# Down products two steps behind, down weights split one step later, in the FFN blocks of a three-layer kernel

### What is the reference?

```python
def swiglu(h, w_gate, w_up, w_down):                     # layers 0 and 1
    return (jax.nn.silu(h @ w_gate) * (h @ w_up)) @ w_down

def conv_ffn(x, g, w_up, dw_w, dw_b, w_down):            # layer 2
    h = causal_depthwise_conv(rms_norm_2(x, g) @ w_up, dw_w, dw_b)
    gate, up = h[..., :D_FF_2], h[..., D_FF_2:]
    return (jax.nn.silu(gate) * up) @ w_down

def first_block(x, ...):
    for i in range(2):
        x = x + (pool_mixer(...) if i == 0 else mla(...))
        x = x + swiglu(rms_norm(x, norm_ffn[i]), ffn_w_gate[i], ffn_w_up[i], ffn_w_down[i])
    return rms_norm(x, norm_final)

def second_block(x, mem, ...):
    x = x + mixers(...) @ w_out
    x = x + memory_cross_attention(x, mem, ...)
    return rms_norm_2(x + conv_ffn(x, ...), final_norm_g)
```

### What was edited?

On TensorE, `up(1)` and `up(2)` now come before `down(0)`, and from there `down(j - 2)` follows `up(j)`; the last three down products stay behind `up(21)`. On ScalarE, step j makes the high part of the down weights of step j + 1 instead of j + 2. On VectorE, in layers 0 and 1, step j makes the low part of the down weights of step j itself, behind `hl`, instead of those of step j + 1. The order of the loads on SyncE, GpSimd's program and the number of slots stay.

```diff
@@ ScalarE, step(j, i, jj), behind hh
                     if jj == 0:
                         if layer == 2:
                             after(before)
-                        dhi((m0 + 1) % 3, m0 + 1, 16 * ((m0 + 1) // 3 + 1))
                         next_weights()
-                    if i is not None or jj + 2 < STEPS:
-                        s2_ = (m0 + jj + 2) % 3
-                        q = 16 * ((m0 + jj + 2) // 3 + 1) + (0 if i is None else 32 * i)
-                        dhi(s2_, m + 2, q)
+                    if i is not None or jj + 1 < STEPS:
+                        s1_ = (m0 + jj + 1) % 3
+                        q = 16 * ((m0 + jj + 1) // 3 + 1) + (0 if i is None else 32 * i)
+                        dhi(s1_, m + 1, q)
@@ VectorE, step(j, i, jj), behind hl
                     if layer < 2:
-                        if i is not None or jj + 1 < STEPS:
-                            down_lo((m0 + jj + 1) % 3, m + 1)
+                        down_lo(s, m)
@@ VectorE, ffn, ahead of step 0
                 if layer < 2:
                     after(before)
-                    down_lo(m0 % 3, m0)
                 step(0, None, 0)
@@ TensorE, ffn
-                for j in range(1, 7):
+
+                up(1, 1)
+                for j in range(2, 7):
                     up(j, j)
-                    down(j - 1, j - 1, j == 1)
+                    down(j - 2, j - 2, j == 2)
                 with pe.Fori(1, LOOPED // 6) as i:
                     for s in range(1, 7):
                         up(6 * i + s, s)
-                        down(6 * i + s - 1, s - 1)
-
-                up(LOOPED + 1, LOOPED + 1)
-                down(LOOPED, LOOPED)
-                for j in range(LOOPED + 2, STEPS):
+                        down(6 * i + s - 2, s - 2)
+
+                for j in range(LOOPED + 1, STEPS - 1):
                     up(j, j)
+                    down(j - 2, j - 2)
+                up(STEPS - 1, STEPS - 1)
                 last_downs()
```

### Where does the old version spend its time?

One profiled execution on the slowest core, in us unless ns is written; L12 is line 12 of the kernel. 1 busy time (PEld: TensorE's weight loads), 2 busy tenths in 40 slices (PEclk: granted clock), 3 DMA queues, 4 the chain that ended last, 5 costly groups with the idle time before them and its releaser, 6 DMA issues.

```text
span 935.2 us, 15256 instructions
## 1 busy us (share of the span) xinstructions
PE 891.6 (95%) x5692; PEld 801.6 (86%) x5692; DVE 636.2 (68%) x966; ACT 469.9 (50%) x734; POOL 126.0 (13%) x96
## 2 busy tenths in 40 slices
PE   3899999999998999999999999999999989999996
PEld 3888888888997788888888999998798889999995
DVE  3897776676555668667777686986744676666655
ACT  4864444443554565444444634555543565555542
POOL 1200000000000000000000500001000264444441
PEclk9999999999999999999999999999999999999999
DMA  9767666663340468666664665312454586666601
GB/s 303 216 198 207 202 191 181 188 182 117 111 179 31 136 183 258 187 183 194 202 197 140 161 184 182 123 47 68 138 188 125 153 234 200 201 177 176 189 23 45
DMA packets 187173, 154.27 MB, mean 165 GB/s; under 512 B 6338, under 2 KB 172446, under 8 KB 187118
## 3 DMA queue, kind: packets, MB, share of 16 engines
q1 hardware_dynamic: 185517, 149.19, 53.2%
q0 software_dynamic: 752, 2.39, 1.0%
q10 hardware_dynamic: 848, 1.92, 0.6%
HBM read 151.92 MB, written 1.05 MB: 164 GB/s over the span
## 4 chain that ended last, share of the span: by engine, by line
PE 85%; DVE 6%; ACT 4%; issue 2%; POOL 2%; DMA 1%; SPq 0%; DVEq 0%; ACTq 0%
PE bank L1697 17%; PE bank L1699 17%; PE bank L1698 17%; PE bank L1825 16%; PE bank L1827 8%; DMA raw<-in_pool_w 1%; PE bank L2113 1%; PE bank L1789 1%; DVE wl L988 1%; PE bank L2136 1%; PE bank L1714 1%; ACT wh L559 1%; PE bank L2314 1%; POOL st L1609 1%; DVE xhl L997 1%
## 5 line engine op out<-in xcount | busy, mean ns | idle before, releaser
L1825 PE MATMUL bank<-xhl,wh 128*128 128x512 f32 x672 | 235.1, 394 | 0.6 <-DVE wl L988 0.6
L1827 PE MATMUL bank<-xhl,wl 128*128 128x256 f32 x672 | 186.3, 277 | 0.0
L1825 PEld LDWEIGHTS bank<-xhl,wh 128*128 128x128 f32 x672 | 126.0, 187 | 29.9 <-DVE wl L988 0.8
L1697 PE MATMUL bank<-xhl,wh 128*128 128x256 f32 (+1 forms) x520 | 148.0, 285 | 0.8 <-DVE xhl L1247 0.7
L1699 PE MATMUL bank<-xhl,wl 128*128 128x256 f32 (+1 forms) x520 | 146.9, 283 | 0.0
L1698 PE MATMUL bank<-xhl,wh 128*128 128x256 f32 (+1 forms) x520 | 146.9, 283 | 0.0
L988 DVE TENSOR_TENSOR wl<-raw,wh 128x2048 fp32r<-128x2048 f32 (+5 forms) x53 | 111.9, 2119 | 44.0 <-ACT wh L559 44.0
L627 ACT ACTIVATE wh<-raw 128x2048 fp32r<-128x2048 f32 x57 | 109.2, 1916 | 55.4 <-PE bank L1827 52.2
L1827 PEld LDWEIGHTS bank<-xhl,wl 128*128 128x128 f32 x672 | 126.2, 188 | 1.8
L1697 PE MATMUL bank<-dh,hh 128*128 128x512 f32 x264 | 103.5, 392 | 5.5 <-DVE hl L1108 5.5
L559 ACT ACTIVATE wh<-raw 128x2048 fp32r<-128x2048 f32 (+5 forms) x53 | 93.9, 1778 | 27.0 <-PE bank L1699 10.0
(11 more groups left out here) (301 smaller groups left out, 1661.0 us busy)
## 6 DMA issues: line engine op xcount, KB each, us to landing
raw<-in_ffn_w_up SPq DMA_DIRECT2D x88, 512.0 KB, 6.1
draw<-in_ffn_w_down SPq DMA_DIRECT2D x66, 512.0 KB, 3.6
raw<-in_ffn_w_gate SPq DMA_DIRECT2D x44, 512.0 KB, 5.0
raw<-in_w_in SPq DMA_DIRECT2D x18, 512.0 KB, 4.9
raw<-in_xattn_wk SPq DMA_DIRECT2D x8, 512.0 KB, 4.7
raw<-in_mla_w_o SPq DMA_DIRECT2D x8, 512.0 KB, 4.1
raw<-in_xattn_wv SPq DMA_DIRECT2D x8, 512.0 KB, 4.6
raw<-in_w_out SPq DMA_DIRECT2D x8, 512.0 KB, 4.1
```

The source lines that it names most:

```text
L1697: pe.matmul(outp, a_hi, b_hi, start=start, stop=False, **kw)
L1825: pe.matmul(b[:, :].rearrange("p (a s) -> p a s", a=2), wh[ns][:, a:a + P], xhl[:, :, k, :], start=k == 0, stop=False, skip_group_check=True)
L1827: ins = pe.matmul(b[:, 0:SEQ], wl[ns][:, a:a + P], xh[:, k, :], start=False, stop=k == KD - 1, skip_group_check=True)
```

### How long did it take before?

| what | value |
|---|---|
| time, median of 3 runs | 935.73 us |
| profiled execution, own time | 936.92 us |
| profiled execution, span | 935.2 us |
| PE busy | 891.6 us (95%) |
| DVE busy | 636.2 us (68%) |
| ACT busy | 469.9 us (50%) |
| POOL busy | 126.0 us (13%) |
| idle before L1697 (down products), ended by `hl` L1108 | 5.5 us |
| DMA bytes over the span | 154.27 MB, mean 165 GB/s |
| granted TensorE clock, mean | 0.997 |

### What did the forecast say?

TensorE bounded the FFN layers at 8.4 us a step; an 11.3 us load loop would take over in layers 0 and 1. Sum: 935.7 + 114 (two layers) + 3 - 2 (saved waits) = 1051 us, between 1005 and 1078.

### Did it help?

Change in run time: +14.1%.

The changed kernel takes 1067.46 us, the median of 4 runs (1065.47 to 1072.97), against 935.79 us before: a ratio of 1.1405, 95% interval 1.1383 to 1.1427. The profiled execution, the fastest of the four, has a span of 1063.7 us, 128.5 us more than the 935.2 us of before.

The account below looks back on a forecast made before the run.

Parts of the forecast that it names:

- The direction and the mechanism: FFN layers 0 and 1: a load loop closing once per step makes the kernel slower, chance 0.94; faster 0.04.
- The length of the loop: Layers 0 and 1, `dl` to next `dl` through up issue, landing, `wh`, `hh`, `hl`: 11.3 us a turn, 19 turns.
- The base: FFN step before the change, TensorE busy without a gap: 8.4 us between two `dl`, giving a 55 us loss a layer.
- The end of the layers: Last steps of layers 0 and 1: TensorE loses slack that the old last steps had, a few us.
- The sum: Whole kernel: 935.7 + 114 + 3 - 2 = 1051 us.
- Layer 2: Layer 2, where GpSimd splits early: up load lands by 836.4, `wh` wants it at 836.75; just fits, 0 to 8 us.
- The saved waits: Layers' starts: waits of down products for `hl`, 5.5 us in all, saved there to give back about 2 us.

### Why was the prediction right, and where its size was off?

**The main cause.** The change made a loop that closes once a step out of one that closed once in two. In layers 0 and 1 the low part of a down weight, made one step later, releases the down load of three steps on. In the one queue of SyncE the gate and up loads of the following step stand behind that load. ScalarE needs them in the very next step, ahead of `hh`, and behind `hh` and `hl` comes the next low part. In the trace the turns take 11.5 us on average, against 8.0 us a step before, and these two layers lost 63.5 and 64.2 us, together all but 0.8 of the 128.5 us by which the profiled execution grew. The experiments show it from four sides. With the splits alone moved and TensorE's order untouched the kernel took 1069.5 us (one run). With TensorE's order alone changed it took 936.38 us. With everything changed, but the gate and up loads put ahead of the down load in the queue, it took 934.49 us. With everything changed, but `hh` put ahead of the copy that waits for the load, it took 934.81 us (one run).

**The direction and the mechanism** were forecast as they came: the loop and its members, that it would close once a step only in layers 0 and 1, and that TensorE's new order would bring next to nothing. The Trainium skill, on the page "DMA: Bandwidth & Descriptors", section "Anatomy of one DMA — SWDGE (gpsimd) path", says that DMA engines do not wait on semaphores and that any such wait is spent on the issuing sequencer before dispatch. That section is on loads issued by GpSimd, and these are issued by SyncE; the trace agrees for them too: the gate load went out 0.93 us behind a down load that had waited for `dl`, and with the gate and up loads put ahead of the down load in the program the loss of 132 us was gone.

**The length of the loop** was put at 11.3 us, as 1.29 us to the up issue, 6.2 us to landing and 3.8 us to the end of the next `dl`. A turn in the middle of layer 0 took 1.56 + 6.35 + 3.82 = 11.73 us. On average it was (271.17 - 53.33) / 19 = 11.47 us in layer 0, from the `hl` of step 0 to that of step 19, and 11.51 us in layer 1. Over 19 turns the forecast was 3 to 4 us a layer too small by this.

**The base was mis-sized more.** The prediction set the loop against 8.4 us a step, the distance of two `dl` in the middle of the layer, and got 2.9 x 19 = 55 us. But the kernel before went from the `hl` of step 0 to that of step 19 in 207.55 - 54.97 = 152.6 us, or 8.03 us a step. Its first steps were only 7.1, 6.4 and 6.4 us apart, and the later ones 8.3 us on average:

```profile
54.97 0.42 DVE L1108 TENSOR_TENSOR hl<-pr,hh 128x256 fp32r<-128x256 f32 x1 [0.53 <-ACT hh L641]
...
62.02 0.42 DVE L1108 TENSOR_TENSOR hl<-pr,hh 128x256 fp32r<-128x256 f32 x1 [0.48 <-ACT hh L641]
...
68.39 0.43 DVE L1108 TENSOR_TENSOR hl<-pr,hh 128x256 fp32r<-128x256 f32 x1 [0.48 <-ACT hh L641]
...
74.75 0.42 DVE L1108 TENSOR_TENSOR hl<-pr,hh 128x256 fp32r<-128x256 f32 x1 [0.48 <-ACT hh L641]
...
83.05 0.43 DVE L1108 TENSOR_TENSOR hl<-pr,hh 128x256 fp32r<-128x256 f32 x1 [0.65 <-ACT hh L641]
```

In those steps VectorE never stood idle for longer than 0.5 us, and it found the gate products ready: it was catching up with a TensorE that was ahead of it. The loop took that catching up away as well. This is another 7 us a layer, and 19 x (11.47 - 8.03) = 65 us is what layer 0 lost up to step 19; layer 1 lost 66 us.

**The end of the layers** was held to cost TensorE a few us more, 2 us a layer in the sum. It gave 1.8 us back in layer 0 and 1.9 us in layer 1: in layer 0 the last two steps took 12.2 us where they had taken 14.0 us, as no up load of the layer was left to wait for.

**The sum.** The forecast growth was 115 us, 13.5 us less than the 128.5 us of the profiled executions. By the medians, which grew by 131.7 us, the forecast of 1051 us fell 16.5 us short; the 3 us between the two are the spread of the runs. The layers up to step 19 were put 21 us too low, and the ends of the layers 8 us too high, so two errors partly cancelled. Layer 2, put 2 us too high, and the saved waits make up the rest.

**Layer 2** was put at 0 to 8 us, and the first to last `hl` grew by 1.4 us. There GpSimd makes the low parts as soon as the high part is there, and the loop spans two steps. It just fits, but only in pairs of steps. The starts of ScalarE's `hh` in the changed kernel:

```profile
942.77 0.42 ACT L641 ACTIVATE hh<-pr 128x256 fp32r<-128x256 f32 x1 [0.95 <-DVE pr L1094]
...
949.06 0.42 ACT L641 ACTIVATE hh<-pr 128x256 fp32r<-128x256 f32 x1 [1.00 <-DVE pr L1094]
...
959.98 0.42 ACT L641 ACTIVATE hh<-pr 128x256 fp32r<-128x256 f32 x1 [0.95 <-DVE pr L1094]
...
966.16 0.42 ACT L641 ACTIVATE hh<-pr 128x256 fp32r<-128x256 f32 x1 [1.35 <-DVE pr L1094]
```

Here the steps alternate between 6.3 and 10.9 us, 17.2 us for two against 17.0 us before. The other runs show that this cost nothing that can be measured. With the gate and up loads put ahead of the down load all steps of the middle are 8.5 us long, and from the first `hl` to the last it took 177.2 us; with TensorE's order alone changed, 177.1 us. With the splits alone moved the steps alternate as well, and it took 175.2 us, against 175.9 us before. So the 1.4 us go with TensorE's new order and not with the loop.

**The saved waits** were put at 2 us. The waits for `hl` did go, from 5.5 to 0.9 us in the changed kernel, but the longest of them, 2.6 us at the start of layer 2, came back as a wait of 2.8 us for `wl` at the same place. Outside the three stretches from first to last `hl` the changed kernel gained 0.6 us in all. With TensorE's order alone changed the time was 936.38 us against 936.98 us, a ratio of 1.0001 (0.9990 to 1.0012), so nothing was left to be measured. With the whole change, and the gate and up loads ahead of the down load, there was a gain of 0.36% (0.20 to 0.53%) over the kernel before; which of its parts makes that was not tried.

### What carries over to other kernels?

A wait in a load queue holds back everything behind it, so a buffer that is released a step later can delay other buffers' loads too, not only its own. Before moving a release, follow it once round: release, issue, landing, first use, and what stands behind that use in its engine's order; if that comes back to the next release, the loop's length divided by the number of steps that it spans is a floor under the step. Here the loop was cut at either of two members, by swapping issues in the queue (934.49 us) or instructions on ScalarE (934.81 us), and neither cost any time; the other members were not tried. And take the step that the loop is set against from the whole stretch that it replaces: here the middle showed 8.4 us a step, and the stretch 8.03 us.

### What did the runs show of the hardware?

The granted clock fell where TensorE had a wait of a few us in each step, though it was busy for most of the time. With the splits alone moved TensorE waited 2.2 us on average, and 4.0 us at most, ahead of each of 42 down products (91.7 / 42), and in layer 1 the granted clock was between 0.66 and 1.00 in stretches of 10 us:

```profile
410.00:420.00 10.00, 8.84 (x48) 1.00 0.53 159
420.00:430.00 10.00, 6.20 (x19) 0.66 0.44 131
430.00:440.00 10.00, 9.80 (x53) 1.00 0.38 115
440.00:450.00 10.00, 6.40 (x31) 0.85 0.32 91
```

The columns are the stretch, its length, PE busy with the count of matmuls, the granted clock, the DMA share and GB/s. The values below 1 are means over 2.4 and 1.2 GHz. In the second stretch, the down products behind a wait of 3.80 us took 0.63 us each, and the up product behind them 0.39 us again:

```profile
424.62 0.79 PE L1694 MATMUL bank<-dh,hh 128*128 128x512 f32 x1 [3.80 <-DVE dl L1118]
...
427.77 0.63 PE L1695 MATMUL bank<-dl,hh 128*128 128x512 f32 x1
...
429.90 0.39 PE L1822 MATMUL bank<-xhl,wh 128*128 128x512 f32 x1
```

In the changed kernel, with the waits parted between up and down products, the mean over the span was 0.980, and here it was 0.962. No cost of that can be told: the 1069.5 us of this one run lie within the 1065.47 to 1072.97 us of the changed kernel. That fits a TensorE that is no member of the loop. The other surprise was how little a free DMA helped. In the changed kernel it moved 131 GB/s between 140 and 170 us, with nothing in flight for about 5 us of each turn. The up load of 512 KB still took 6.2 us, as at 205 GB/s before. In both the down, gate and up loads of a step went out within 1.4 us of each other; that this is why the landing time stayed was not tried.
